# Product-key expert layer with float32 gathers: queries of four heads and the embedding gate made block by block, with other homes for their weights

### What is the reference?

```python
def peer_ffn(h, w_q, sub_k1, sub_k2, u_tab, v_tab):
    q = (h @ w_q).reshape(B, S, PEER_HEADS, 2, PEER_HALF)
    s1 = jnp.einsum('bshd,hnd->bshn', q[..., 0, :], sub_k1)
    s2 = jnp.einsum('bshd,hnd->bshn', q[..., 1, :], sub_k2)
    v1, i1 = lax.top_k(s1, PEER_TOPK)
    v2, i2 = lax.top_k(s2, PEER_TOPK)
    cand_s, cand_i = ...            # all 16 x 16 sums and expert numbers
    top_s, pos = lax.top_k(cand_s, PEER_TOPK)
    idx = jnp.take_along_axis(cand_i, pos, axis=-1)
    wts = jax.nn.softmax(top_s, axis=-1)
    # per block of 128 tokens
    act = jax.nn.gelu(jnp.einsum('thkd,td->thk', u_tab[idx], x))
    return jnp.einsum('thk,thkd->td', act * wts, v_tab[idx])

for i in range(DEPTH):
    mix = token_mixer(h, ...)
    h = layer_norm(ALPHA * h + mix)
    ffn = peer_ffn(h, ...)
    ple = jax.nn.sigmoid(h @ ple_gate[i]) * (p[i] @ ple_proj[i])
    h = layer_norm(ALPHA * h + ffn + ple)
```

### What was edited?

Queries of heads 1, 2, 3 and 5 are made for one block at a time (`qbh`, `qb`, 128 columns), block 0's before or among block 0's rows, block 1's late among block 0's rows or among block 1's rows (`row1`). The gate of the embedding is made per block as well, block 1's among block 1's rows; the base (residual and embedding) of block 1 is added to the accumulator at row 60. The order before the first row changes: block 0's query of head 1 comes right after the scores of head 0. The extras change: heads 1 and 2 and the projection now pass through the ring of 7, and heads 3, 4 and 5 and half of the gate's second half have other homes; the order of SyncE's transfers follows. Block 1's rows are written out instead of looped on TensorE, VectorE and ScalarE. The last two gathers of block 1 are each split in a u half and a v half, both u halves first. In the mixer, `fs` comes ahead of `pt`. The diff, cut to its core:

```diff
@@ -118,8 +119,8 @@
 
         out = [("shares", *divmod(k - 1, 4))] if 1 <= k < 9 else []
         out += [("fo", *divmod(k - 3, 4))] if k >= 3 else []
-        out += [("pt", *divmod(k - 2, 4))] if 2 <= k < 10 else []
-        return out + (fs(*divmod(k, 4)) if k < 8 else [])
+        out += fs(*divmod(k, 4)) if k < 8 else []
+        return out + ([("pt", *divmod(k - 2, 4))] if 2 <= k < 10 else [])
 
...
     s += [("outa", 0), ("mT", 1, 1), ("outa", 1)]
     s += [("out", 0, 0), ("out", 0, 1), ("out", 1, 0), ("stats", 0), ("ln1", 0), ("out", 1, 1)]
     s += [("h1T", 0, 0), ("h1T", 0, 1), ("stats", 1), ("ln1", 1), ("wq0", 0), ("sc", 0, 0)]
-    s += [("h1T", 1, 0), ("h1T", 1, 1), ("select", 0), ("wq0", 1), ("sc", 1, 0), ("texp", 0)]
-    s += [("wqh", 0, 1), ("wq", 0, 1), ("sc", 0, 1), ("sc", 1, 1)]
-    s += [("wqh", 1, 0), ("wq", 1, 0)]
-    beside = {(0, 1): [("sc", 0, 2), ("sc", 1, 2)], (0, 6): [("wqh", 1, 1)], (0, 9): [("wq", 1, 1)], (0, 11): [("sc", 0, 3), ("sc", 1, 3)]}
-    halves_at, gate_at = (20, 25, 31, 36, 42, 47, 53, 58), (70, 75, 80, 85, 91, 96, 101, 106)
-    beside |= {divmod(n, TOPK): [("wq" if i % 2 else "wqh", 2 + i // 4, i // 2 % 2)] for i, n in enumerate(halves_at)}
-    beside |= {divmod(n + 3, TOPK): [("sc", 0, 4 + i), ("sc", 1, 4 + i)] for i, n in enumerate(halves_at[1::2])}
-    beside |= {divmod(62 + 3 * b, TOPK): [("pp", 0, b), ("pp", 1, b)] for b in range(2)}
-    beside |= {divmod(n, TOPK): [("pgw", j // 4, j % 4)] for j, n in enumerate(gate_at)}
-    beside |= {divmod(gate_at[4 * c + 3] + 1, TOPK): [("pg", c, 0), ("pg", c, 1)] for c in range(2)}
-    for r in range(EH):
-        for i in range(TOPK):
-            s += [("row", r, i)] + beside.get((r, i), [])
-    s += [("ln2", 0), ("experts", 1), ("ln2", 1)]
+    s += [("select", 0), ("qbh", 0, 1), ("qb", 0, 1), ("h1T", 1, 0), ("h1T", 1, 1), ("sc", 0, 1), ("texp", 0), ("wq0", 1), ("sc", 1, 0)]
+    first, second = {}, {}
+
+    def apart(beside, b, hd, rows):
+
+        for kind, n in zip(("qbh", "qb", "sc"), rows):
+            beside[n] = [(kind, b, hd)]
+
+    def together(hd, rows):
+
+        for kind, n in zip(("wqh", "wq"), rows):
+            first[n] = [(kind, hd // 2, hd % 2)]
+        first[rows[2]] = [("sc", b, hd) for b in range(NB)]
+
+    def gated_embedding(beside, b, rows):
+
+        for n, (c, j) in zip(rows, itertools.product(range(2), range(4))):
+            beside[n] = [("pgw", c, j, b)]
+            if j == 3:
+                beside[n + 1] = [("pg", c, b)]
+
+    apart(first, 0, 2, (1, 2, 5))
+    apart(first, 0, 3, (8, 10, 13))
+    together(4, (16, 21, 24))
+    apart(first, 0, 5, (28, 31, 34))
+    together(6, (38, 43, 46))
+    together(7, (50, 55, 58))
+    apart(first, 1, 1, (62, 65, 68))
+    apart(first, 1, 2, (71, 74, 77))
+    for b in range(NB):
+        first[80 + 4 * b] = [("pp", c, b) for c in range(2)]
+    gated_embedding(first, 0, (88, 91, 94, 97, 100, 103, 106, 109))
+    apart(second, 1, 3, (2, 5, 8))
+    apart(second, 1, 5, (12, 15, 18))
+    gated_embedding(second, 1, (24, 28, 32, 36, 40, 44, 48, 52))
+    for n in range(RANKS):
+        s += [("row", *divmod(n, TOPK))] + first.get(n, [])
+    s += [("ln2", 0), ("experts", 1)]
+    for n in range(RANKS):
+        s += [("row1", *divmod(n, TOPK))] + second.get(n, [])
+    s += [("ln2", 1)]
     return s
 
 
...
@@ -198,10 +226,15 @@
 
 
 PE_STEPS = [first_products(L) for L in range(DEPTH)]
-ACT_STEPS = rows_later(("wq", "sc", "pp", "pg"), 1)
+ACT_STEPS = rows_later(("wq", "qb", "sc", "pp", "pg"), 1)
 DVE_STEPS = rows_later(("pg",), 2)
 FILLS = [s for s in STEPS if s[0] not in NO_BANK]
 NBANK = 6
+
+
+def query(b, hd):
+
+    return ("qb", b, hd) if hd in APART else ("wq", hd // 2, hd % 2) if hd else ("wq0", b)
 
 
...
-            made = ("wq", hd // 2, hd % 2)
-            g.append(([made], False, [made, made]))
+            made = [query(b, hd) for b in range(NB if hd in APART else 1)]
+            g.append((made, False, [made[-1], made[-1]]))
         else:
             g.append(([("wq0", 0), ("wq0", 1)], False, [("wq0", 1), ("wq0", 1)]))
             g.append(([("sc", 0, 0), ("sc", 1, 0)], False, [("sc", 1, 0)]))
             g.append(([("sc", b, hd) for hd in range(1, EH) for b in range(NB)], False, [("sc", 1, 4), ("sc", 1, EH - 1)]))
...
@@ -243,11 +276,11 @@
 GROUP_OF = {step: i for i, g in enumerate(GROUPS) for step in g[0]}
 PIECES = [(i, j) for i, g in enumerate(GROUPS) for j in range(len(g[2]))]
 SPLIT_PIECES = [(i, j) for i, j in PIECES if GROUPS[i][1]]
-QUERY_PIECES = [[(GROUP_OF[("wq", hd // 2, hd % 2) if hd else ("wq0", 0)], j) for j in range(2)] for hd in range(EH)]
+QUERY_PIECES = [[(GROUP_OF[query(0, hd)], j) for j in range(2)] for hd in range(EH)]
 KEY_PIECES = [(GROUP_OF["sc", 0, 1], j) for j in range(2)]
-PROJECTION_PIECES = [(GROUP_OF["pp", 0, 0], j) for j in range(2)]
-EXTRAS = QUERY_PIECES[4] + QUERY_PIECES[5] + PROJECTION_PIECES
-EXTRAS += QUERY_PIECES[3] + QUERY_PIECES[6] + QUERY_PIECES[7] + QUERY_PIECES[1] + QUERY_PIECES[2] + QUERY_PIECES[0] + KEY_PIECES
+LAST_GATE_PIECES = [(GROUP_OF["pg", 1, 0], j) for j in (2, 3)]
+EXTRAS = QUERY_PIECES[3] + QUERY_PIECES[5] + LAST_GATE_PIECES
+EXTRAS += QUERY_PIECES[4] + QUERY_PIECES[6] + QUERY_PIECES[7] + QUERY_PIECES[0] + KEY_PIECES
 RING_PIECES = [piece for piece in PIECES if piece not in EXTRAS]
 COUNTED = [(i, j) for i, j in RING_PIECES if GROUPS[i][2][j] is None]
...
@@ -500,13 +536,13 @@
                 return hi_all[:, hi_slot(L, e) * PIECE:][:, 0:PIECE]
             if piece in KEY_PIECES:
                 return hidden[:, KT * T + j * PIECE:][:, 0:PIECE]
-            if piece in QUERY_PIECES[3]:
+            if piece in QUERY_PIECES[4]:
                 return scs_flat[:, (2 * j + 1) * PIECE:][:, 0:PIECE]
             if piece in QUERY_PIECES[6]:
                 return emb_gate[:, j, :]
             if piece in QUERY_PIECES[7]:
                 return base[:, j, :]
-            return slots[5 + [piece in q for q in QUERY_PIECES].index(True)][:, j * PIECE:][:, 0:PIECE]
+            return slots[5][:, j * PIECE:][:, 0:PIECE]
 
         def extra_free(L, piece):
...
@@ -590,11 +626,9 @@
                 sp.dma_start(h[:, b, :], x[b * P:(b + 1) * P, :]).then_inc(x_in[b], 16)
             o = RING_PIECES.index((GROUP_OF["out", 0, 0], 0))
             g1, b1 = RING_PIECES.index((GROUP_OF["gate", 1, 1, 0], 0)), RING_PIECES.index((GROUP_OF["br", 1, 0, 0], 0))
-            early = QUERY_PIECES[2] + QUERY_PIECES[1] + QUERY_PIECES[3]
-            ahead = {g1 + 2 + 2 * i: early[i:i + 1] for i in range(6)} | {b1 + 8 + 2 * i: QUERY_PIECES[7][i:i + 1] for i in range(2)}
+            ahead = {g1 + 2 + 2 * i: QUERY_PIECES[4][i:i + 1] for i in range(2)} | {b1 + 8 + 2 * i: QUERY_PIECES[7][i:i + 1] for i in range(2)}
             ahead |= {o + 2 * i + 1: QUERY_PIECES[6][i:i + 1] for i in range(2)} | {o + 7: QUERY_PIECES[0]}
-            ahead |= {o + 10: QUERY_PIECES[4][:1], o + 11: QUERY_PIECES[4][1:], o + 12: QUERY_PIECES[5][:1]}
-            ahead |= {o + 13: QUERY_PIECES[5][1:] + KEY_PIECES, o + 14: PROJECTION_PIECES}
+            ahead |= {o + 13: KEY_PIECES + QUERY_PIECES[3], o + 15: QUERY_PIECES[5] + LAST_GATE_PIECES}
             stream = [(L, i, piece) for L in range(DEPTH) for i, piece in enumerate(RING_PIECES)]
             for n, (L, i, piece) in enumerate(stream):
...
@@ -675,21 +709,40 @@
                     if kind == "experts":
                         b = step[1]
                         n0 = (L * NB + b) * RANKS
-                        with pool.Fori(0, EH) as r:
+
+                        def number(r, i):
+
+                            pool.wait_ge(row_used, r * TOPK + (n0 + i + 1))
+                            pool.nop(nofuse=True)
+                            if i % HALF == 0:
+                                pool.wait_ge(idx_ready, r * 2 + (2 * (L * NB + b) * EH + i // HALF + 1))
+                                pool.nop(nofuse=True)
+                            if i % RING == 0:
+                                nc.gpsimd.tensor_copy(stage[:, i:i + RING], idxu[:, bass.ds(r * TOPK + (b * RANKS + i), RING)]).then_inc(idx_staged, 1)
+                                pool.wait_ge(idx_staged, r * 2 + (L * 2 * EH + i // RING + 1))
+                                pool.nop(nofuse=True)
+                            return bass.IndirectOffsetOnAxis(stage[:, i:i + 1], 0)
+
+                        with pool.Fori(0, EH - 1) as r:
                             for i in range(TOPK):
-
-                                pool.wait_ge(row_used, r * TOPK + (n0 + i + 1))
-                                pool.nop(nofuse=True)
...
-                                    bass.IndirectOffsetOnAxis(stage[:, i:i + 1], 0)).then_inc(slot_in[i % RING], 16)
+                                at_row = number(r, i)
+                                nc.gpsimd.indirect_dma_start(slots[i % RING][:, :], None, experts[:, :], at_row).then_inc(slot_in[i % RING], 16)
```

(188 more changed lines are left out.)

155 lines of the change are left out of this document (28 added, 127 removed).

### What did one profiled run look like?

How to read it: one execution, slowest core, us unless ns; L and a number is a source line. 1 busy time by engine, 2 the same in 40 slices (tenths; PEclk the granted TensorE clock), 3 DMA queues, 4 the chain that set the end, 5 groups by cost and what they waited for, 6 DMA issues and landing times.

```text
span 1879.6 us, 26288 instructions
## 1 busy us (share of the span) xinstructions
PE 1703.6 (91%) x7264; PEld 983.4 (52%) x7264; DVE 1368.3 (73%) x3501; ACT 901.1 (48%) x2245; POOL 687.9 (37%) x585
## 2 busy tenths in 40 slices
PE   8999999999998778788799999999999988887876
PEld 7987887555443222222289778865544432222222
DVE  5887768877677777776469876687777777777754
ACT  5656544454444444444365665335444454444443
POOL 0110003444444555555311100044444554555553
PEclk9999999999999999999999999999999999999999
DMA  6543769999999999999955347799999999999996
GB/s 247 183 125 133 261 229 408 426 427 426 418 426 424 427 426 427 427 428 427 402 183 171 125 158 245 262 426 426 427 424 407 427 427 426 427 427 428 428 427 290
DMA packets 106728, 660.59 MB, mean 351 GB/s; under 512 B 11888, under 2 KB 12288, under 8 KB 40064
## 3 DMA queue, kind: packets, MB, share of 16 engines
q0 software_dynamic: 75376, 546.57, 69.2%
q1 hardware_dynamic: 31248, 112.74, 17.8%
HBM read 658.20 MB, written 1.06 MB: 351 GB/s over the span
## 4 chain that ended last, share of the span: by engine, by line
PE 61%; DMA 18%; issue 9%; ACT 6%; DVE 5%; POOL 1%; DVEq 1%; ACTq 0%; POOLq 0%; SPq 0%
PE acc L896 18%; DMA cst<-experts_dram,stage 8%; PE psum L728 7%; PE psum L729 6%; PE psum L730 6%; PE psum L759 5%; PE acc L915 5%; DMA arena<-experts_dram,stage 5%; DMA arena<-experts_dram,idxu 4%; PE psum L791 2%; PE acc L728 1%; PE acc L729 1%; PE acc L730 1%; PE psum L818 1%; ACT L1315 1%
## 5 line engine op out<-in xcount | busy, mean ns | idle before, releaser
L915 PE MATMUL acc<-arena 128*128 128x512 f32 x896 | 443.3, 623 | 117.5 <-ACT arena L1321 117.4
L896 PE MATMUL acc<-arena 128*128 128x512 f32 x896 | 407.6, 600 | 24.3 <-ACT arena L1295 23.8
L690 POOL DMA_INDIRECT arena<-experts_dram,stage x224 | 301.1, 1344 | 229.2 <-PE acc L915 180.5
L1726 DVE CUSTOM_DVE_ANT_0 arena<-arena,h 128x1024 f32<-128x1024 f32 x224 | 274.7, 1226 | 141.9 <-DMA arena<-experts_dram,stage 60.3
L915 PEld LDWEIGHTS acc<-arena 128*128 128x128 f32 x896 | 158.3, 194 | 400.8 <-issue 400.7
L672 POOL DMA_INDIRECT arena<-experts_dram,idxu x224 | 253.5, 1132 | 290.5 <-PE acc L896 262.9
L1696 DVE CUSTOM_DVE_ANT_0 arena<-arena,h 128x1024 f32<-128x1024 f32 x224 | 274.6, 1226 | 112.5 <-DMA arena<-experts_dram,idxu 106.7
L896 PEld LDWEIGHTS acc<-arena 128*128 128x128 f32 x896 | 165.8, 190 | 239.6 <-issue 165.7
L1575 DVE TENSOR_TENSOR raw_r<-raw,w_hi_r 128x1024 fp32r<-128x1024 f32 x150 | 179.7, 1234 | 63.8 <-ACT w_hi_r L1201 63.1
L1315 ACT ACTIVATE gel<-dots 128x1 f32<-128x1 f32 x256 | 51.9, 203 | 294.0 <-DVE dots L1726 292.8
L1201 ACT ACTIVATE w_hi_r<-raw 128x1024 fp32r<-128x1024 f32 x152 | 153.9, 1053 | 50.1 <-DMA raw<-weights_dram 49.9
(11 more groups left out here) (297 smaller groups left out, 2703.6 us busy)
## 6 DMA issues: line engine op xcount, KB each, us to landing
raw<-weights_dram SPq DMA_DIRECT2D x168, 512.0 KB, 3.6
arena<-weights_dram SPq DMA_DIRECT2D x20, 512.0 KB, 4.6
w_hi<-weights_dram SPq DMA_DIRECT2D x12, 512.0 KB, 5.9
lnr<-lnrows_dram POOLq DMA_DIRECT2D x4, 1024.0 KB, 6.7
arena<-experts_dram,idxu POOLq DMA_INDIRECT x224, 12.0
arena<-experts_dram,stage POOLq DMA_INDIRECT x224, 13.8
lnr<-cum_dram POOLq DMA_DIRECT2D x2, 1024.0 KB, 8.6
cst<-weights_dram SPq DMA_DIRECT2D x4, 512.0 KB, 5.4
```

Source lines behind the costliest of these rows:

```text
L690: nc.gpsimd.indirect_dma_start(slots[i % RING][:, :], None, experts[:, :], bass.IndirectOffsetOnAxis(stage[:, i:i + 1], 0)).then_inc(slot_ ...
L896: last = mm(acc[:, c * 512:(c + 1) * 512], diag[:, i % 4, :], slots[n % RING][:, D + c * 512:D + (c + 1) * 512], start=n == 0, stop=n == R ...
L915: last = mm(acc[:, c * 512:(c + 1) * 512], diag[:, i % 4, :], slots[i % RING][:, D + c * 512:D + (c + 1) * 512], start=False, stop=ends)
L1726: nc.vector.tensor_tensor_reduce(slots[i % RING][:, 0:D], slots[i % RING][:, 0:D], h[:, b, :], 1.0, 0.0, ALU.mult, ALU.add, dots[:, i:i + ...
```

### What were the times without the change?

| what | value |
|---|---|
| time, median of 3 runs | 1881.78 us (1881.67 to 1882.1) |
| profiled execution, its own time | 1881.38 us |
| its span | 1879.6 us |
| TensorE (PE) busy | 1703.6 us, 91% |
| VectorE (DVE) busy | 1368.3 us, 73% |
| ScalarE (ACT) busy | 901.1 us, 48% |
| GpSimd (POOL) busy | 687.9 us, 37% |
| moved by DMA | 660.59 MB, mean 351 GB/s |
| of it gathers (queue q0) | 546.57 MB |

### What was expected?

The prediction took the expert stage to be bound by the DMA engines, not TensorE. Per layer 9.8 - 2.5 - 2.4 + 0.5 = 5.4 us, in all about +10 us, gave 1891.5 us, range 1882 to 1898.

### Faster or slower?

New time over old: 1.011, so slower.

| | before | after |
|---|---|---|
| time, median of 4 runs | 1881.94 us | 1902.95 us (1901.28 to 1903.31) |
| profiled execution, its own time | 1881.38 us | 1903.31 us |
| its span | 1879.6 us | 1901.5 us |
| ratio | 1 | 1.011, 95% interval 1.0098 to 1.0123 |

The account below looks back on a forecast made before the run.

Parts of the forecast that it names:

- The expert stage is bound by the bytes of the DMA engines: Expert stage: time is bytes over rate at 426 to 427 GB/s, so moving TensorE's work gains at most about 2 us per layer.
- Eight weight pieces per layer move from idle time of the DMA engines into the full stream: Start of each layer's gathers: eight weight pieces are issued late, with rows already streaming, costing 9.8 us per layer.
- Holes in the stream are refilled: Expert stage's stream of transfers: small holes are refilled, saving 2 to 3 us per layer, 2.5 in the sum.
- The split of the last gathers saves 2.4 us per layer: Layer's end: with the v half last, dot and weight are done under its transfer, minus 2.4 us per layer.
- Written-out loops add fetches: Block 1's rows, written out instead of looped: more fetches of instructions, estimated at 0.5 us per layer.
- the pieces' term: Start of each layer's gathers: the cost of eight weight pieces issued late, 9.8 us per layer in the forecast's sum.

### Why the kernel was slower than the forecast, and slower at all

The forecast was 1891.5 us with a range of 1882 to 1898; the kernel takes 1902.95 us against 1881.94 before, 21.0 us more where 10 were forecast. The main cause was named rightly: in each layer about seven weight pieces of 0.52 MB that used to be loaded before the stream of gathers was full are now loaded inside it. In the two row stages 7.2 MB more are moved, which is 17 us at 426 GB/s. The sum came out at half, since the gains that were taken off it did not come, and one of them turned into a loss.

- **The expert stage is bound by the bytes of the DMA engines.** Right. In both layers the gathers stream at about 426 GB/s for some 640 us. In layer 0 from 310 to 600 us TensorE's busy time fell from 282 to 265 us by the change, and the last products still ended at 952.8 instead of 941.4 us. The Trainium skill says in "DMA: Bandwidth & Descriptors", section "Issuing engines are not separate DMA queues", that transfers started by different engines run on the same 16 DMA engines and interleave. The traces agree: with 3.43 MB more of weights in the 335 us from 285 us on, the gathers moved 2.88 MB less.

- **Eight weight pieces per layer move from idle time of the DMA engines into the full stream, 1.23 us each, 9.8 us.** The mechanism is right and is the main cause; the count was one too high. Eight more pieces are issued behind 281 us in layer 0, but the stream is full only from about 290 us (335 GB/s in the 5 us before, 419 in the 5 us behind), not from 283 as forecast. The row stages move 3.4 and 3.8 MB more, six and a half and seven pieces: 8.0 and 8.9 us. The runs bear the mechanism out. With the order of transfers and the places of heads 1 and 2 put back, while heads 3 and 5 and the second block's gate stayed among the second block's rows, the kernel took 1883.02 us, 1.0006 of before. The order alone, four pieces per layer, gave back 9.3 us. The kernel before with nothing changed but six pieces per layer issued behind the keys took 1897.31 us, 15.6 us more. With all transfers kept and only 1.8 MB of weight bytes per layer cut, the changed kernel took 1891.6 us, 11.4 us less, where 8.6 are worked out from the rate. In each of these, the time that changed is mostly bytes (8 to 18 us in the two row stages) and in part, 2 to 4 us, the rest of the row stages (holes, start and end), little above the 2 us to which the two can be told apart; so the time divided by the number of pieces, 1.16 to 1.30 us, is not a clean measurement of the 1.23. Heads 1 and 2 were put back together with their places, so the part of their moved work within the last 10.6 us was not measured by itself.

- **Holes in the stream are refilled, minus 2 to 3 us per layer.** This step failed. The prediction itself put the small holes at about 2 us per layer at most and then took 2.5 off. In the kernel before, all the time of layer 0's row stage that is not bytes, its start and its end included, is 3.7 us, so there was hardly so much to win. The small holes around the start closed in part, and others opened: 324 and 399 GB/s in the 20 us from 640 us, behind the block boundary, 401 and 382 in those from 840 us. Against 427 GB/s the first pair is (103 + 28) x 10 us / 427 = 3.1 us. In all, the time that is not bytes grew by 3.9 us in layer 0 and 2.5 us in layer 1, where the forecast had it shrink. In the run with all pieces early, which ends level with before, it is still 4.6 us above before's in the two layers, hidden behind 1.5 us less of bytes and 1.9 us gained outside of the row stages. What opens the hole at the boundary is open. Moving the first queries of the second block on by six rows gave 1901.21 us and closed only its second half. Ahead of it TensorE waits 3.85 us in one piece, its granted clock is then 0.50 for 5 us, and slots are handed back later (GpSimd waits 6.13 us for one, 4.98 before).

- **The split of the last gathers saves 2.4 us per layer.** This step failed. With the last two gathers whole again the changed kernel took 1903.07 us, so the split is worth nothing. I had read the wait before the last products as the latency of one row. In the trace the last rows come 2.45 us apart even when the bytes have all but run out (25 GB/s). When the u halves are all there, the dots of three rows run back to back, but their products, 1.8 us a row, queue on TensorE and end no sooner: the wait of the last row became work of three rows.

- **Written-out loops add fetches, 0.5 us per layer.** Not measured by itself, and no row stood behind the 0.5. The queues that carry instructions moved 1.48 MB where they moved 1.28, which at 426 GB/s is 0.5 us for the whole kernel. The run with all pieces early keeps the written-out loops, the split tail, and heads 3 and 5 and the gate block by block, and all of that together with the earlier `fs` is within 0.9997 to 1.0016 of before.

The forecast was 9.8 - 2.5 - 2.4 + 0.5 = 5.4 us per layer, and 10.5 came. What the traces show in its place is 8.5 us of bytes and 3.2 us of holes and rest per layer in the row stages, nothing for the split, and 0.7 us gained outside of them (together 11.0, from two profiled executions that are 21.9 us apart). That 19.6 us, the pieces' term alone, lies so near to the measured 21 is partly luck: it counts one piece too many and no holes.

### What carries over to other kernels?

In a stage that is bound by its stream of transfers, count the bytes that are issued before the stream is full: a prefetch moved behind it costs bytes over rate, however little the engine that uses it is loaded, and a free place that stands unused in the stage before is lost. The issue order of one queue matters as much as the places: a transfer whose place is free waits behind one whose place is not, and the order of six transfers per layer was worth 9.3 us here. Do not read a price per piece off a difference of times until the trace has said how much of it is bytes. Do not take a gain off such a sum for latency hidden at the end until it is seen what queues up once the wait is gone.

### What was not expected of the hardware?

TensorE was through with the work ahead of the first row at 298.3 us, where it had been at 310.7. The first row's dot began at 300.79 us, no sooner than before (300.39), and its weight was ready only behind that. So TensorE sat idle for 6.17 us, and its granted clock fell to 0.50 to 0.51, the lower of its two levels (1.2 GHz): eight products of a row pair took 6.55 us, where the same eight took 3.69 us before, with no idle time ahead of them. The lines are after's, then before's:

```profile
304.50 6.55 PE L955 MATMUL acc<-arena 128*128 128x512 f32 x8 [6.17 <-ACT arena L1249]
```

```profile
310.54 3.69 PE L896 MATMUL acc<-arena 128*128 128x512 f32 x8
```

So an earlier start of a stage can begin with a wait and a slow clock: of the 12.4 us that the reordered start had freed on TensorE, the first two rows kept 3.2 (their products ended at 311.05 against 314.23 us). And a stream that runs out does not stop at once: at the end of the span, with the last gathers whole, rows kept landing 2.45 us apart while only 20 to 61 GB/s flowed, for about 6 us.
